# Block products of gate pairs: partial sums accumulated in PSUM and copied by ScalarE between, in place of seven additions by VectorE

**Trace summary.** How to read it: one execution, slowest core, us unless ns; L and a number is a source line. 1 busy time by engine, 2 the same in 40 slices (tenths; PEclk the granted TensorE clock), 3 DMA queues, 4 the chain that set the end, 5 groups by cost and what they waited for, 6 DMA issues and landing times.

```text
span 1432.1 us, 28796 instructions
## 1 busy us (share of the span) xinstructions
PE 1389.1 (97%) x11782; PEld 1344.0 (94%) x11782; DVE 977.2 (68%) x1731; ACT 539.3 (38%) x797; POOL 80.2 (6%) x120
## 2 busy tenths in 40 slices
PE   6999999999999999999999999999999999999996
PEld 5899999999998999999899897999899999999996
DVE  6446675357547588998998997854554776456745
ACT  5423343224336222524243237422352344224433
POOL 6100000010001000000000000100000000000000
PEclk9999999999999999999999999999999999999998
DMA  9754646454364223213334453626312332323321
GB/s 322 237 177 155 205 149 206 147 168 142 103 208 142 89 88 93 89 60 104 125 128 146 136 169 127 220 91 198 104 59 74 92 117 89 114 76 106 101 77 60
DMA packets 132701, 189.49 MB, mean 132 GB/s; under 512 B 4621, under 2 KB 112545, under 8 KB 132386
## 3 DMA queue, kind: packets, MB, share of 16 engines
q1 hardware_dynamic: 111388, 112.54, 25.0%
q0 software_dynamic: 17136, 66.87, 14.0%
q10 hardware_dynamic: 4070, 8.57, 1.6%
HBM read 173.73 MB, written 15.18 MB: 132 GB/s over the span
## 4 chain that ended last, share of the span: by engine, by line
PE 84%; DVE 10%; ACT 3%; issue 2%; DMA 1%; POOL 0%; DVEq 0%; ACTq 0%
PE pu L646 51%; PE pu L828 13%; PE pu L817 11%; PE pu L660 2%; PE pg L690 2%; DVE w_lo L1680 1%; DMA work<-in_w_ada 1%; PE pg L1064 1%; ACT w_hi L1227 1%; DVE d L2106 1%; DVE w_lo L1969 1%; DVE work L2216 1%; PE pg L726 0%; DVE work L2215 0%; DVE work L2227 0%
## 5 line engine op out<-in xcount | busy, mean ns | idle before, releaser
L1680 DVE TENSOR_TENSOR w_lo<-raw,w_hi 128x1024 fp32r<-128x1024 f32 x152 | 186.1, 1225 | 255.5 <-ACT w_hi L1227 255.4
L1227 ACT CAST w_hi<-raw 128x1024 fp32r<-128x1024 f32 x152 | 158.9, 1046 | 412.0 <-PE pu L646 373.0
L646 PE MATMUL pu<-h_hi,w_hi 128*128 128x260 f32 x1408 | 288.4, 286 | 4.6 <-DVE work L2381 2.8
L646 PE MATMUL pu<-h_hi,w_lo 128*128 128x260 f32 x1408 | 284.1, 283 | 0.0
L646 PE MATMUL pu<-h_lo,w_hi 128*128 128x260 f32 x1408 | 283.3, 283 | 0.0
L646 PEld LDWEIGHTS pu<-h_hi,w_hi 128*128 128x128 f32 x1408 | 217.7, 189 | 8.7 <-DVE w_lo L1680 4.8
L646 PEld LDWEIGHTS pu<-h_hi,w_lo 128*128 128x128 f32 x1408 | 217.4, 189 | 0.0
L646 PEld LDWEIGHTS pu<-h_lo,w_hi 128*128 128x128 f32 x1408 | 217.2, 189 | 0.0
L2106 DVE SCALAR_TENSOR_TENSOR d<-u,cw,d 128x512 f32<-128x512 f32 x240 | 163.2, 745 | 0.1
L646 PE MATMUL pu<-f_hi,w_hi 128*128 128x260 f32 x704 | 142.9, 284 | 0.0
L646 PE MATMUL pu<-f_hi,w_lo 128*128 128x260 f32 x704 | 141.8, 283 | 0.0
(11 more groups left out here) (352 smaller groups left out, 2369.7 us busy)
## 6 DMA issues: line engine op xcount, KB each, us to landing
raw_a<-in_w_ada POOLq DMA_DIRECT2D x30, 1024.0 KB, 7.9
raw<-in_w_in SPq DMA_DIRECT2D x28, 1024.0 KB, 5.2
raw<-in_ffn_up SPq DMA_DIRECT2D x22, 1024.0 KB, 5.3
raw<-in_ffn_gate SPq DMA_DIRECT2D x21, 1024.0 KB, 5.3
raw<-in_ffn_down SPq DMA_DIRECT2D x16, 1024.0 KB, 5.1
gates_d<-sg ACTq DMA_DIRECT2D x24, 260.0 KB, 2.4
raw<-in_ffn_down SPq DMA_DIRECT2D x8, 768.0 KB, 4.4
work<-gates_d POOLq DMA_DIRECT2D x2, 2080.0 KB, 8.8
```

Of the source, the lines that this page charges most:

```text
L646: last = mm(pu[p][:, e, 0:HALF], w[p][:, k, :], m[:, k, e * HALF:(e + 1) * HALF], start=(k == 0 and j == 0), stop=(k == k_tiles - 1 and j ...
L1227: nc.scalar.copy(w_hi[p][:], raw[:, slot, :, p * P:(p + 1) * P]).then_inc(s_hi, 1)
L1680: V.tensor_tensor(w_lo[p][:], raw[:, slot, :, p * P:(p + 1) * P], w_hi[p][:].bitcast(F32), ALU.subtract).then_inc(s_lo, 1)
```

**Starting point.**

| what | value |
|---|---|
| time, median of 3 runs | 1432.65 us (1431.9 to 1434.09) |
| span of the profiled execution | 1432.1 us |
| TensorE (PE) matmul busy | 1389.1 us, 97% |
| VectorE (DVE) busy | 977.2 us, 68% |
| ScalarE (ACT) busy | 539.3 us, 38% |
| chain that ended last | PE 84%, DVE 10%, ACT 3%, issue 2%, DMA 1% |
| share of that chain on the block products (L817) and on the up pairs (L828) | 11% and 13% |
| ScalarE's copy of the first product, 128x260 (L1355) | 0.38 us, 16 times |
| one VectorE addition of a product, 128x260 (L1995) | 0.43 us |
| VectorE's product of gate and up, 128x520 (L2000) | 0.70 us, 32 times |

**Task.**

```python
D_MODEL = 1024
D_FF = ((8 * D_MODEL // 3 + 255) // 256) * 256        # 2816

def swiglu(h, w_gate, w_up, w_down):
    return (jax.nn.silu(h @ w_gate) * (h @ w_up)) @ w_down
...
        h = modulate(rms_norm(x, norm_ffn1[i]), sh1, sc1)
        x = x + 0.5 * gt1[:, None, :] * swiglu(h, ffn1_gate[i], ffn1_up[i], ffn1_down[i])
...
        h = modulate(rms_norm(x, norm_ffn2[i]), sh3, sc3)
        x = x + 0.5 * gt3[:, None, :] * swiglu(h, ffn2_gate[i], ffn2_up[i], ffn2_down[i])
```

**Patch.** The turn's order becomes P1, P2, P6, P5, P7, U0A, P4, P3, U0B, U1A, U1B: the first half of the first up unit moves between P7 and P4. P1, P6, P7 and P4 are all accumulated in one PSUM bank `a`; ScalarE copies what stands there after P1, P6 and P7 (`p1`, `u2`, `u3`) and applies Silu straight to the bank after P4. P5 and P3 are accumulated in a second bank `c`, and P2 stands in `b`. VectorE adds three times in a turn where it added seven times. `a` and `c` lie in one pair of banks (`own`), `b` and the first up unit in the other (`other`), and the pairs change roles from turn to turn. The semaphore waits follow. Two semaphores of an unrelated spill are merged into one; that part is left out below.

```diff
@@ -45,7 +45,8 @@
 GROUPS = [6, 8, 8]
 TURN = 11
 TURNS = 4
-P1, P2, P6, P5, P7, P4, P3, U0A, U0B, U1A, U1B = range(TURN)
+P1, P2, P6, P5, P7, U0A, P4, P3, U0B, U1A, U1B = range(TURN)
+UP_BLOCKS = (U0A, U0B, U1A, U1B)
 SUM_OF = {P5: 0, P6: 1, P7: 2, P3: 3}
 W_IN = {"ca": 0, "cb": 1024, "q": 2048, "k": 2560, "v": 3072, "r": 4096, "a": 5120,
         "gc": 5136, "gg": 6160}
...
@@ -221,7 +222,7 @@
         lb = sb("lb", [P, HEADS, N])
         rows_a, rows_l = lb[:, 0:2, 0:256], lb[:, 1:4, 0:NP]
         sg = sb("sg", [P, 4, N])
-        p1, u2, v2, u3 = (sg[:, 2 + j // 2, j % 2 * HALF:(j % 2 + 1) * HALF] for j in range(4))
+        p1, u2, u3 = (sg[:, 2 + j // 2, j % 2 * HALF:(j % 2 + 1) * HALF] for j in range(3))
         mod = sb("mod", [P, NADA, 10])
         vt = sb("vt", [P, NVEC + NADA])
         cw = sb("cw", [P, TAPS * KT])
...
@@ -330,8 +331,8 @@
         s_bhi, s_blo, s_bd = sem("w_block_hi_ready"), sem("w_block_lo_ready"), sem("w_block_used")
         s_graw, s_uraw, s_wsum = sem("gate_pair_loaded"), sem("up_pair_loaded"), sem("w_sum_ready")
         s_tf, s_th, s_tl = sem("h_sum_ready"), sem("h_sum_hi_ready"), sem("h_sum_split")
-        s_p1, s_u2, s_v2, s_u3 = sem("p1_read"), sem("u2_ready"), sem("v2_ready"), sem("u3_ready")
-        s_c11, s_c12, s_c2 = sem("c11_ready"), sem("c12_ready"), sem("c21_ready")
+        s_p1, s_u2, s_u3 = sem("p1_read"), sem("u2_read"), sem("u3_read")
+        s_c11, s_c12, s_c22 = sem("c11_ready"), sem("c12_ready"), sem("c22_ready")
         s_sg, s_um = sem("gate_tile_ready"), sem("up_unit_multiplied")
         s_ahi, s_a, s_x = sem("hidden_hi_ready"), sem("hidden_split"), sem("x_updated")
 
...
@@ -809,65 +810,68 @@
                                                    ident[0:124, 0:124])
                     last.then_inc(s_tp, 1)
 
-            def product(j, bank, hi, lo):
+            def product(j, bank, hi, lo, start=True):
 
                 pe.wait_ge(s_blo, j + 1)
                 for k in range(4):
                     for n, (w, m) in enumerate(((w_hi, hi), (w_hi, lo), (w_lo, hi))):
                         last = mm(bank, w_block(w, j)[:, k, :], m[:, k, :],
-                                  start=(k == 0 and n == 0), stop=(k == 3 and n == 2))
+                                  start=(start and k == 0 and n == 0), stop=(k == 3 and n == 2),
+                                  skip_group_check=not start)
                 last.then_inc(s_bd, 1)
 
-            def up_unit(j, p):
-
-                for half in range(2):
-                    pe.wait_ge(s_blo, j + half + 1)
-                    for k in range(4):
-                        for n, (w, m) in enumerate(((w_hi, h_hi), (w_hi, h_lo), (w_lo, h_hi))):
-                            for e in range(2):
-                                last = mm(pu[p][:, e, 0:HALF], w_block(w, j + half)[:, k, :],
-                                          m[:, 4 * half + k, e * HALF:(e + 1) * HALF],
-                                          start=(half == 0 and k == 0 and n == 0), stop=(half == 1 and k == 3 and n == 2))
-                    last.then_inc(s_bd, 1)
+            def up_half(j, p, half):
+
+                pe.wait_ge(s_blo, j + 1)
+                for k in range(4):
+                    for n, (w, m) in enumerate(((w_hi, h_hi), (w_hi, h_lo), (w_lo, h_hi))):
+                        for e in range(2):
+                            last = mm(pu[p][:, e, 0:HALF], w_block(w, j)[:, k, :],
+                                      m[:, 4 * half + k, e * HALF:(e + 1) * HALF],
+                                      start=(half == 0 and k == 0 and n == 0), stop=(half == 1 and k == 3 and n == 2))
+                last.then_inc(s_bd, 1)
 
             def sums_of_blocks(which, g):
 
 
                 for it, t in turns(which, g):
                     j = TURN * t
-                    a0, a1, b0, b1 = (pu[p][:, e, 0:HALF] for p in range(2) for e in range(2))
+                    own, other = it % 2, 1 - it % 2
+                    a, b, c = pu[own][:, 0, 0:HALF], pu[other][:, 0, 0:HALF], pu[own][:, 1, 0:HALF]
                     m = ADA_UP[g] + 2 * it if which == 1 else LATE0
                     if it == 0:
                         pe.wait_ge(s_evac[0], at[f"down{which}_{g}"] // 2)
                     else:
                         pe.wait_ge(s_um, 2 * t - 1)
-                    product(j + P1, a0, h_block(h_hi, 0, 0), h_block(h_lo, 0, 0))
-                    product(j + P2, a1, h_block(h_hi, 1, 0), h_block(h_lo, 1, 0))
+                    product(j + P1, a, h_block(h_hi, 0, 0), h_block(h_lo, 0, 0))
                     if it == 0:
                         pe.wait_ge(s_evac[1], at[f"down{which}_{g}"] // 2)
                     else:
                         pe.wait_ge(s_um, 2 * t)
+                    product(j + P2, b, h_block(h_hi, 1, 0), h_block(h_lo, 1, 0))
                     pe.wait_ge(s_tl, 4 * which)
-                    product(j + P6, b0, t_hi[:, 1], t_lo[:, 1])
-                    product(j + P5, b1, t_hi[:, 0], t_lo[:, 0])
                     pe.wait_ge(s_p1, t + 1)
-                    product(j + P7, a0, t_hi[:, 2], t_lo[:, 2])
+                    product(j + P6, a, t_hi[:, 1], t_lo[:, 1], start=False)
+                    product(j + P5, c, t_hi[:, 0], t_lo[:, 0])
+                    pe.wait_ge(s_u2, t + 1)
+                    product(j + P7, a, t_hi[:, 2], t_lo[:, 2], start=False)
                     pe.wait_ge(s_c11, t + 1)
-                    product(j + P4, a1, t_hi[:, 3], t_lo[:, 3])
+                    up_half(j + U0A, other, 0)
                     if m < LATE0:
                         ada(Lin(m))
                         ada(Lin(m + 1))
-                    pe.wait_ge(s_u2, t + 1)
-                    product(j + P3, b0, h_block(h_hi, 1, 1), h_block(h_lo, 1, 1))
                     pe.wait_ge(s_u3, t + 1)
-                    pe.wait_ge(s_c2, t + 1)
-                    up_unit(j + U0A, 0)
+                    product(j + P4, a, t_hi[:, 3], t_lo[:, 3], start=False)
+                    pe.wait_ge(s_c22, t + 1)
+                    product(j + P3, c, h_block(h_hi, 1, 1), h_block(h_lo, 1, 1), start=False)
+                    up_half(j + U0B, other, 1)
                     if m < LATE0:
                         ada_transpose(Lin(m))
                         ada_transpose(Lin(m + 1))
-                    pe.wait_ge(s_v2, t + 1)
+                    pe.wait_ge(s_sg, 3 * t + 1)
                     pe.wait_ge(s_c12, t + 1)
-                    up_unit(j + U1A, 1)
+                    up_half(j + U1A, own, 0)
+                    up_half(j + U1B, own, 1)
 
             def y_transposes(t):
 
...
@@ -1341,7 +1345,7 @@
                     act.wait_ge(s_wsum, 4 * t + SUM_OF[pos] + 1)
                     src = w_sum[:, SUM_OF[pos]]
                 else:
-                    act.wait_ge(s_graw if pos < U0A else s_uraw, 16 * (t + 1))
+                    act.wait_ge(s_uraw if pos in UP_BLOCKS else s_graw, 16 * (t + 1))
                     src = raw_block(pos)
                 nc.scalar.copy(w_block(w_hi, j), src).then_inc(s_bhi, 1)
 
...
@@ -1349,10 +1353,17 @@
 
 
                 for it, t in turns(which, g):
+                    a = pu[it % 2][:, 0, 0:HALF]
                     for pos in range(TURN):
                         act.wait_ge(s_bd, TURN * t + pos + 1)
                         if pos == P1:
-                            nc.scalar.copy(p1, pu[0][:, 0, 0:HALF]).then_inc(s_p1, 1)
+                            nc.scalar.copy(p1, a).then_inc(s_p1, 1)
+                        if pos == P6:
+                            nc.scalar.copy(u2, a).then_inc(s_u2, 1)
+                        if pos == P7:
+                            nc.scalar.copy(u3, a).then_inc(s_u3, 1)
+                        if pos == P4:
+                            af(sg[:, 1, 0:HALF], a, ACT.Silu).then_inc(s_sg, 1)
                         if pos + 4 < TURN:
                             block_hi(it, t, pos + 4)
                         elif it + 1 < TURNS:
...
@@ -1360,13 +1371,13 @@
                         elif pos in (U0B, U1B):
                             k = (pos - U0B) // 2
                             split_hi(Lin(at[f"down{which}_{g}"] + k), k, 0)
+                        if pos == P4:
+                            act.wait_ge(s_c22, t + 1)
+                            af(sg[:, 1, HALF:N], sg[:, 1, HALF:N], ACT.Silu).then_inc(s_sg, 1)
                         if pos == P3:
-                            act.wait_ge(s_c2, t + 1)
-                            af(sg[:, 1, :], sg[:, 1, :], ACT.Silu).then_inc(s_sg, 1)
-                            ada_part(0, ADA_UP[g] + 2 * it, None)
-                        if pos == U0A:
                             act.wait_ge(s_c12, t + 1)
                             af(sg[:, 0, :], sg[:, 0, :], ACT.Silu).then_inc(s_sg, 1)
+                            ada_part(0, ADA_UP[g] + 2 * it, None)
                         if pos in (U0B, U1B):
                             k = (pos - U0B) // 2
```

(41 more changed lines are left out.)

**Forecast.** The prediction took TensorE to bound the kernel where the change acts; only four group starts counted, 4 x 1.43 = 5.7 us, giving 1438.4 us, between 1434.8 and 1440.8 us, with chance 0.80 of slower by over 0.2%.

**After the run.** New time over old: 1.0043, so close to no change.

The changed kernel takes 1439.32 us (median of 5 runs, 1438.01 to 1441.52) against 1433.46 us for the kernel before (5 runs, of which three are those of the table ahead, 1431.9 to 1434.09). The ratio is 1.0043, with a 95% interval of 1.0031 to 1.0054: slower by 0.4%, which is small and yet clear of the noise. The profiled execution has a span of 1438.9 us.

A forecast was written before the change was run, and what follows sets the result against it.

The forecast's parts named there:

- TensorE bounds this part, and its work stays the same: In a stretch of gate turns TensorE is busy all 52.00 us at full clock; number and size of matmuls stay.
- VectorE's relief is worth nothing: Over 16 gate turns, four additions of some 0.43 us fewer each: VectorE 27 us lighter, off the path, worth nothing.
- No new wait inside a turn: Inside gate turns, each new wait has at least one 1.43 us product ahead, against 0.38 or 0.70 us; none bites.
- Each group start loses one whole product, 1.43 us: At four gate group starts, the second product waits for the last down unit's residual: 4 x 1.43 = 5.7 us lost.
- The clock stays at its full level: TensorE's clock is at its full level before and after the change, so nothing is given back.
- The other side: VectorE reaches the residual earlier: Around the hand-over, VectorE reaches the residual earlier, four waits shrink, small gaps elsewhere close: 1432 us; no separate chance given.

**Why the prediction was right.**

The main cause of the 6 us is a hand-over of PSUM at the start of each of the four gate groups. The change puts the second product of a group into the pair of banks that the last unit of the down projection has just filled, where before only the third product went there. VectorE empties that pair late, when it adds the unit to `x` (the residual), and TensorE's weight loads waited 7.6 us for it where they had waited 1.9 us: 5.7 us more, four products of 1.43 us. With nothing but this wait moved one product ahead, the kernel before took 1439.39 us, as long as the changed kernel's 1439.32; with VectorE's residual moved ahead of two weight splits, the changed kernel took 1433.38 us, and with the second product in another bank in the first turns 1432.73 us, against 1433.0 us for the kernel before.

**TensorE bounds this part, and its work stays the same.** Right. It is busy 91.00 of 91.00 us inside the first group after the change, with 11782 matmuls and 1389 us in the whole kernel before and after, and the second turn of that group took 24.12 us in both.

**VectorE's relief is worth nothing.** Right. With four additions less in each turn it came out 28.0 us lighter, where 27 had been estimated, ScalarE 10.6 us heavier. With the hand-over out of the way the changed kernel was level with the one before (ratios 1.0000 and 0.9999), so 28 us off an engine that nobody waited for bought nothing measurable.

**No new wait inside a turn.** Right. Inside the turns no product waited for a copy by ScalarE or an addition by VectorE. A turn became 0.03 us longer in the last group (21.58 to 21.61), 0.3 us in all groups together; what costs it is not shown. Reading a bank between products that accumulate in it worked as it stands in the Trainium skill, "PSUM — Partial Sum Buffer", section "The four PSUM rules": hardware allows a synchronised read of a partial sum in the middle of an accumulation group. The trace agrees: such copies took 0.38 us each, between two products that accumulate in the same bank, while TensorE worked on another bank for at least one product of 1.43 us.

**Each group start loses one whole product, 1.43 us.** Right in place and mechanism, close in size: 1.54 to 1.57 us in three groups. When the fifth product starts these groups are 1.44 to 1.46 us behind, as forecast; the remaining 0.1 us is that of the turns.

**The clock stays at its full level.** Wrong for the first group. There TensorE stood still for 2.07 us, the longest of the four waits, and 0.8 us after it started again the granted clock was 0.50 (1.2 GHz) for 3.4 us; this group lost 2.97 us, one product and 1.5 us by the clock (16 matmuls that start 0.22 us apart and not 0.12). Four predicted waits were read only as time standing still, and not as something the clock might answer. That the total was hit so closely (5.7 us predicted, 5.9 by the medians) is in part luck. In the profiled executions the groups alone grew by 7.6 us and the span by 6.8, and it was that little only because a slow stretch in the mixing block, worth 1.5 us, was there before and missing after. Each kernel has one trace, so how often its other runs slowed is not shown.

**The other side: VectorE reaches the residual earlier.** It did not happen. The residual's place is fixed by what stands ahead of it in VectorE's order: two low parts, which themselves wait for ScalarE (idle for 1.63 us in the second group), and in the first group weight sums and modulation. The removed additions lie elsewhere, so taking them away moved nothing here.

**What to carry to other kernels.**

When a change gives PSUM banks new roles, go through the first pass after every other stage by itself: in the steady turns each wait had products in front of it, and the whole cost lay in 4 of 16 turns, where the bank's last reader belonged to the stage before. When an engine empties a bank that TensorE needs next, put that reading first in its order, ahead of work that has slack; here that one move was worth the 6 us of the change. And a row of zero or tiny waits is not slack: before the change the third product already waited for the residual (1.9 us over four groups), so the product by which the need came earlier cost its full length.

**What the runs showed of the hardware.**

The granted clock fell to 0.50 for 3.4 us after a wait of 2.07 us on an engine otherwise busy without a break, while waits of 1.53 to 1.69 us at the same place in other groups left it at 1.00. It was no fixed answer to a length, though. Another wait of 2 us, in the mixing block, was followed by such a stretch in the kernel before (wait 1.98 us, at 924.7) and in two of the experiments (1.97 and 2.01 us), and not in the changed kernel (1.97 us) nor in the other two (1.97 and 2.01 us). Short waits did it too: in all six traces the clock fell near 1040 us, in the kernel before at 1040.8, after waits of 1.09, 0.80 and 0.59 us within 10 us, and in the kernel before with the residual first it fell at 865.5 us after waits of 0.54 and 0.37 us. The two kernels with the 2.07 us wait in the first group both slowed there, the other four did not. A stretch cost 1.5 us: 16 matmuls start in 3.4 us that take 1.9 us at a pace of 0.12. The Trainium skill, "TensorE: Matmul & The Clock Gate", Part 1, says of the slow matmuls at a kernel's start that the same kernel shows different numbers of them from run to run. No run here shows that of one kernel, as each has one trace; the fall after 924 us, there in three traces of six kernels that do the same work at that place, points the same way. What exactly makes it fall after one such wait and not after another stays open.
